# The memory's norm behind its transposes, and the rotary angles later, in a two-layer encoder trunk

### What is the reference?

```python
def rms_norm(x, g):
    y = xf * lax.rsqrt(jnp.mean(xf * xf, axis=-1, keepdims=True) + EPS)
    return (y * g.astype(jnp.float32)).astype(x.dtype)

mem_n = rms_norm(mem, g_mem)                        # 256 memory rows of 1024, once
for l in range(DEPTH):                              # 2 layers
    h = rms_norm(x, g_mix[l])
    qa, ka, va, cq, ckv, kr, qm, gates = split(h @ w_in[l])
    y_a = window_gqa(rotary(qa), rotary(ka), va)
    y_b = latent_attention(cq, ckv, kr, ...)
    kv = (mem_n @ w_mem_kv[l]).reshape(b, n_mem, 2, M_HEADS, M_HEAD_DIM)
    k, v = kv[:, :, 0], kv[:, :, 1]                 # memory's keys and values
    y_m = attention(qm, k, v)
    x = x + (gated sum of the three, each @ w_branch) @ w_out[l]
    x = x + (dense SwiGLU in layer 0, top-2-of-8 experts in layer 1)
```

### What does the change do?

The norm of the memory is taken apart. The raw memory is turned as soon as it is loaded. `g_mem` is loaded as 8 rows of 128 by a DMA that ScalarE issues, TensorE turns it to one column per block, and the two halves of the split of `memT` multiply by it. The rstd is made later. VectorE writes it on a diagonal (`mem_diag`), TensorE multiplies by ones (`rstd_rows`) to get it along the columns of every partition, VectorE copies it to `mem_rows`, and `keys_out`, which moves from ScalarE to VectorE, multiplies the keys by it. `values_out` multiplies by it per partition. The first chunk of keys is projected in an order that asks for the lo part of the weights last (`first_keys`). `reduced_angles` moves behind the split of the first chunk of `qa`. POOL makes the mask and loads positions and frequencies first, and loads the gain of layer 0 before the small vectors. `mem_rows` is spilled and loaded back too. In layer 0 ScalarE takes the sine (`ACT.Sin`) behind the split of `hT`, and VectorE makes layer 1's keys, `keys_out(1)`, between the splits of two chunks of the dense layer.

```diff
     transposed(("memT",))
+    psum(("mem_rows",), 0)
@@ SyncE @@
-            sp.dma_start(gain[:, :], A["g_mem"].partition_broadcast(P)).then_inc(mem_gain_loaded, 16)
             for key in mixer_chunks(0):
                 load(key)
+                if key == ("qa", 0, 3):
+                    wait_read(sp, ("mem_rows",))
+                    sp.dma_start(rows_spill, mem_rows[:, :]).then_inc(mem_saved, 16)
...
+                    sp.dma_start(mem_rows[:, :], rows_spill).then_inc(mem_back, 16)
@@ GpSimd, behind the positions and the mask @@
-            rstd_of(0)
...
+            rstd_of(0, mem_rstd)
+            load_gain(1, A["g_mix"][0])
             for l in range(DEPTH):
                 pool.dma_start(g_lat[:, l, 0:Q_RANK], A["g_q_lat"][l].partition_broadcast(P)).then_inc(small_loaded, 16)
...
-            load_gain(1, A["g_mix"][0])
             for l in range(DEPTH):
                 rstd_of(2 * l + 1)
@@ ScalarE @@
+            eng.dma_start(mem_gain_rows[:, :], A["g_mem"].rearrange("(k p) -> k p", p=P)).then_inc(mem_gain_loaded, 16)
+            def mem_hi(i):
+                wait_full(eng, ("memT", i // 2, "area"))
+                for k in range(2 * i, 2 * (i + 1)):
+                    c = TOK * (k % 4)
+                    ins = s.activation(memT_hi[:, k, :], ps[i // 2][:, c:c + TOK], ACT.Copy, scale=mem_gain[:, k:k + 1])
+                ins.then_inc(hi_copied, 1)
...
+            mem_square(0)
+            eng.wait_ge(mem_gain_ready, 1)
+            for i, key in enumerate(opening[0:4]):
+                mem_hi(i)
                 hi_of(key)
+            mem_square(1)
+            hi_of(opening[4])
             eng.wait_ge(x_loaded, 16)
+            eng.wait_ge(meansq_ready, NT)
...
-            keys_out(0)
...
+            for key in opening[5:]:
+                hi_of(key)
@@ VectorE @@
+                for t in range(NT):
+                    ins = v.tensor_scalar(vM[:, l, t, :], area(key)[:, 512 * t:512 * (t + 1)], mem_rstd[:, t:t + 1],
+                                          None, ALU.mult)
+            def keys_out(l):
+                key = ("memk", l)
+                wait_full(eng, key)
+                v.tensor_tensor(kM[:, l, :, :], area(key)[:, :].rearrange("p (h n) -> p h n", h=M_HEADS),
+                                mem_rows[:, :].unsqueeze(1).to_broadcast([P, M_HEADS, TOK]),
+                                ALU.mult).then_inc(psum_free[areas[key]], 1)
...
-            norm(0, normed, normed)
+            for t in range(NT):
+                norm_mean(0, t)
+            lo_of(opening[4])
...
+            for t in range(NT):
+                eng.wait_ge(rstd_ready, t + 1)
+                v.tensor_scalar(mem_diag[:, t, :], ident[:, :], mem_rstd[:, t:t + 1], None, ALU.mult).then_inc(norm_done, 1)
+            lo_of(opening[5])
             wait_full(eng, ("memT", 1, "area"))
             norm(1, x, normed)
-            for key in opening[6:] + mixer_chunks(0)[0:2]:
+            lo_of(opening[6])
+            wait_full(eng, ("mem_rows",))
+            v.tensor_copy(mem_rows[:, :], area(("mem_rows",))[:, 0:TOK]).then_inc(psum_free[0], 1)
+            wait_read(eng, ("mem_rows",))
+            keys_out(0)
+            for key in opening[7:] + mixer_chunks(0)[0:1]:
                 lo_of(key)
+            reduced_angles()
@@ TensorE @@
-            keep_busy(27, ps[3][:, 0:P])
+            keep_busy(5, ps[3][:, 0:P])
+            pe.wait_ge(mem_gain_loaded, 16)
+            nc.tensor.transpose(ps[2][:, 0:KD], mem_gain_rows[:, :], ident[0:KD, 0:KD]).then_inc(mem_gain_turned, 1)
+            keep_busy(2, ps[3][:, 0:P])
             transposes(("memT",), 0)
-            keep_busy(7, ps[3][:, 0:P])
-            for c in range(4):
+            keep_busy(8, ps[3][:, 0:P])
+            first_keys()
+            for c in range(1, 4):
...
                     mem_values(l, c)
+                    if l == 0 and c == 0:
+                        rstd_rows()
```

More of the change, by code:

```diff
@@ L481, in trunk_kernel @@
         zero_rows = sb("zero_rows", [P, D])
+        mem_rows = sb("mem_rows", [P, TOK])
+        mem_diag = sb("mem_diag", [P, NT, P])
+        mem_ones = sb("mem_ones", [P, P])
+        mem_gain_rows = sb("mem_gain_rows", [KD, P])
         ffn.close()
         mem_spill = [nc.dram_tensor(f"mem_spill{i}", (P, KD * TOK), F32, kind="Internal").ap() for i in range(2)]
+        rows_spill = nc.dram_tensor("rows_spill", (P, TOK), F32, kind="Internal").ap()
         mixer.close()
@@ L1017, in transposed, with mem_square @@
                     transposed_part(name, a, dst)
-            for t in range(NT):
+            eng.dma_start(mem_gain_rows[:, :], A["g_mem"].rearrange("(k p) -> k p", p=P)).then_inc(mem_gain_loaded, 16)
[5 more added lines that the diff above has]
+                ins.then_inc(hi_copied, 1)
+            def mem_square(t):
                 eng.wait_ge(mem_loaded[t], 16)
@@ L1361, in norm_apply @@
                 eng.wait_ge(rstd_ready, NT * n + t + 1)
[L1362 to L1365, removed]
+                eng.wait_ge(gain_loaded, 16 * n)
                 v.scalar_tensor_tensor(dst[:, t, :], src[:, t, :], rstd[:, t:t + 1], gain[:, :],
@@ L1446, in reduced_angles @@
                 v.tensor_scalar(r, r, PI_BELOW, -PI_BELOW, ALU.min, ALU.max).then_inc(angles_ready, 1)
-            norm(0, normed, normed)
+            v.memset(mem_ones[:, :], 1.0).then_inc(mem_ones_ready, 1)
+            eng.wait_ge(mem_gain_turned, 1)
+            v.tensor_copy(mem_gain[:, :], ps[2][:, 0:KD]).then_inc(mem_gain_ready, 1)
+            eng.wait_ge(mem_gain_ready, 1)
             for i, key in enumerate(opening[0:4]):
-                lo_of(key)
[L1451 to L1454, removed]
+                eng.wait_ge(hi_copied, tl.after("hi_copied", ("memT", i)))
+                for k in range(2 * i, 2 * (i + 1)):
+                    c = TOK * (k % 4)
+                    ins = v.scalar_tensor_tensor(memT_lo[:, k, :], ps[i // 2][:, c:c + TOK], mem_gain[:, k:k + 1],
+                                                 memT_hi[:, k, :].bitcast(F32), ALU.mult, ALU.subtract)
+                ins.then_inc(hT_split, 1)
+                lo_of(key)
+            for t in range(NT):
+                norm_mean(0, t)
+            lo_of(opening[4])
+            eng.wait_ge(constants, 3)
+            for t in range(NT):
+                eng.wait_ge(rstd_ready, t + 1)
+                v.tensor_scalar(mem_diag[:, t, :], ident[:, :], mem_rstd[:, t:t + 1], None, ALU.mult).then_inc(norm_done, 1)
+            lo_of(opening[5])
             wait_full(eng, ("memT", 1, "area"))
             norm(1, x, normed)
-            for key in opening[6:] + mixer_chunks(0)[0:2]:
+            lo_of(opening[6])
[4 more added lines that the diff above has]
+            for key in opening[7:] + mixer_chunks(0)[0:1]:
                 lo_of(key)
+            reduced_angles()
             for l in range(DEPTH):
                 todo = mixer_chunks(l)
-                done = [2 if l == 0 else 0]
+                done = [1 if l == 0 else 0]
                 def ahead(key, more=3):
@@ L1668, in _ @@
                 if l == 0:
-                    for key in dense_first[2:SPLIT]:
-                        lo_of(key)
+                    lo_of(dense_first[2])
+                    eng.wait_ge(mem_back, 48)
+                    keys_out(1)
+                    lo_of(dense_first[3])
                 if l == 0:
@@ L1932, in transposes @@
                             wait_free(pe, (*name, a, "area"))
-                    pe.wait_ge(norm_done, NT * n + t + 1)
+                    if n:
+                        pe.wait_ge(norm_done, NT * n + t + 1)
+                    else:
+                        pe.wait_ge(mem_loaded[t], 16)
                     for a in range(2):
@@ L1991, in mem_values @@
                                   banks(("memv", l), 512), 2, 512, c == 0, c == 3))
+            def first_keys():
+                key = ("memk", 0, 0)
+                n = slot(key) % SPLIT
+                o = area(("memk", 0))
+                for i, (w, rows) in enumerate(((whi, memT_hi), (whi, memT_lo), (wlo, memT_hi))):
+                    if i == 0:
+                        pe.wait_ge(chunk_hi, chunk_no(key, 0) + 1)
+                        pe.wait_ge(hi_copied, tl.after("hi_copied", ("memT", 0)))
+                    elif i == 1:
+                        wait_piece(("memT",), 0)
+                    else:
+                        wait_chunk(key)
+                    for kk in range(2):
+                        for j in range(4):
+                            ins = mm(o[:, TOK * j:TOK * (j + 1)], w[n][:, 512 * kk + P * j:512 * kk + P * (j + 1)],
+                                     rows[:, kk, :], start=i == 0 and kk == 0 and j % 2 == 0, stop=False,
+                                     skip_group_check=True)
+                used(ins)
+            def rstd_rows():
+                key = ("mem_rows",)
+                wait_free(pe, key)
```

(5 more changed lines are left out.)

43 lines of the change are left out of this document (19 added, 24 removed).

### Where does the old version spend its time?

The page is one execution under the profiler, slowest core; times in us unless marked ns, Lnnn a source line. Parts: engine busy times, 40 slices in busy tenths (PEclk is TensorE's granted clock), DMA queues, the critical chain, the costliest instruction groups (busy, mean ns, idle before and its releaser), DMA issues.

```text
span 1704.8 us, 26590 instructions
## 1 busy us (share of the span) xinstructions
PE 1687.0 (99%) x8763; PEld 1428.0 (84%) x8763; DVE 1336.0 (78%) x1388; ACT 1167.0 (68%) x1361; POOL 69.9 (4%) x91
## 2 busy tenths in 40 slices
PE   9999999999999999999999999999999999999997
PEld 8977889999988877888888888888888888888886
DVE  7675575455457664889999989998899999899998
ACT  6565644444444655578888787787878888887876
POOL 4000000000000000020000000000000000000020
PEclk9999999999999999999999999999999999999999
DMA  9634468666656443699999999999999999999994
GB/s 347 184 109 116 150 226 305 181 194 185 185 161 199 129 114 112 234 377 402 382 364 395 372 377 401 363 386 389 370 388 376 363 404 376 370 396 373 376 351 164
DMA packets 169910, 496.46 MB, mean 291 GB/s; under 512 B 15584, under 2 KB 17680, under 8 KB 169344
## 3 DMA queue, kind: packets, MB, share of 16 engines
q1 hardware_dynamic: 165168, 480.57, 77.9%
q0 software_dynamic: 4688, 15.18, 2.8%
HBM read 482.56 MB, written 13.13 MB: 291 GB/s over the span
## 4 chain that ended last, share of the span: by engine, by line
PE 92%; ACT 3%; DVE 3%; issue 1%; POOL 0%; DVEq 0%; ACTq 0%; POOLq 0%
PE ps L1885 85%; PE ps L2352 1%; ACT probs L1130 1%; PE ps L2161 1%; PE ps L2144 1%; ACT probs L1122 1%; PE ps L2131 1%; PE ps L1946 1%; DVE wlo L1332 1%; DVE row_max L1563 1%; DVE probs L1558 1%; ACT whi L990 1%; PE ps L2133 0%; PE ps L1937 0%; PE ps L2359 0%
## 5 line engine op out<-in xcount | busy, mean ns | idle before, releaser
L1332 DVE TENSOR_TENSOR wlo<-raw,whi 128x1024 fp32r<-128x1024 f32 x767 | 909.4, 1218 | 272.0 <-ACT whi L990 251.9
L990 ACT ACTIVATE whi<-raw 128x1024 fp32r<-128x1024 f32 (+1 forms) x768 | 800.9, 1058 | 322.6 <-PE ps L1885 308.8
L1885 PE MATMUL ps<-whi,xg_hi 128*128 128x512 f32 x896 | 352.0, 393 | 0.0
L1885 PE MATMUL ps<-wlo,xg_hi 128*128 128x512 f32 x896 | 349.0, 390 | 0.0
L1885 PE MATMUL ps<-whi,xg_lo 128*128 128x512 f32 x896 | 348.7, 389 | 0.0
L1885 PEld LDWEIGHTS ps<-whi,xg_hi 128*128 128x128 f32 x896 | 168.2, 188 | 36.3 <-DVE wlo L1332 2.5
L1885 PEld LDWEIGHTS ps<-wlo,xg_hi 128*128 128x128 f32 x896 | 168.2, 188 | 35.2
L1885 PEld LDWEIGHTS ps<-whi,xg_lo 128*128 128x128 f32 x896 | 168.3, 188 | 34.0
L1885 PE MATMUL ps<-whi,actm_hi 128*128 128x512 f32 x448 | 175.9, 393 | 0.0
L1885 PE MATMUL ps<-wlo,actm_hi 128*128 128x512 f32 x448 | 174.7, 390 | 0.0
L1885 PE MATMUL ps<-whi,actm_lo 128*128 128x512 f32 x448 | 174.4, 389 | 0.0
(11 more groups left out here) (324 smaller groups left out, 2171.8 us busy)
## 6 DMA issues: line engine op xcount, KB each, us to landing
raw<-in_w_down_exp SPq DMA_DIRECT2D x216, 512.0 KB, 6.3
raw<-in_w_gate_exp SPq DMA_DIRECT2D x210, 512.0 KB, 5.7
raw<-in_w_up_exp SPq DMA_DIRECT2D x120, 512.0 KB, 5.7
raw<-in_w_in SPq DMA_DIRECT2D x72, 512.0 KB, 3.7
vM<-in_w_up_exp SPq DMA_DIRECT2D x56, 512.0 KB, 5.6
kM<-in_w_up_exp SPq DMA_DIRECT2D x48, 512.0 KB, 5.6
raw<-in_w_gate_dense SPq DMA_DIRECT2D x28, 512.0 KB, 4.0
raw<-in_w_up_dense SPq DMA_DIRECT2D x28, 512.0 KB, 4.4
```

Source lines behind the costliest of these rows:

```text
L990: s.activation(whi[n % SPLIT][:, 0:w], raw[tile(key)][:, 0:w], ACT.Copy).then_inc(chunk_hi, 1)
L1332: v.tensor_tensor(wlo[n % SPLIT][:, 0:w], raw[tile(key)][:, 0:w], whi[n % SPLIT][:, 0:w].bitcast(F32), ALU.subtract).then_inc(chunk_split, 1)
L1885: ins = mm(o, lhsT, rhs, start=start and i == 0, stop=stop and i == 2, skip_group_check=True)
```

### How fast was the old version?

| | |
|---|---|
| median of 3 runs | 1707.51 us (1707.24 to 1707.63) |
| the profiled execution, its own time | 1706.55 us |
| its span, first to last instruction | 1704.8 us |
| TensorE busy | 1687.0 us, 99% |
| VectorE busy | 1336.0 us, 78% |
| ScalarE busy | 1167.0 us, 68% |
| GpSimd busy | 69.9 us, 4% |
| DMA | 496.46 MB, mean 291 GB/s |

### Did it help?

About level: a run takes 0.22% more time than it did.

The changed kernel takes 1711.25 us (median of 17 runs, 1710.32 to 1711.8) against 1707.44 us before (17 runs, 1706.57 to 1708.65). The ratio is 1.0022, 95% interval 1.0015 to 1.0028: it is slower by 3.8 us. That lies just above the 3.4 us (1710.9) from which the prediction counts the kernel as slower, to which it gave 0.35. The forecast was 1710.3 in a range from 1706.5 to 1713.0. The profiled execution took 1710.96 us with a span of 1709.2.

The account below looks back on a forecast made before the run. TensorE bounds the kernel, but VectorE's list would now set `qa`: norm of `x` at 26.7 + 13.0 + 0.3 - 37.24 gives +2.8 us, on 1707.5 makes 1710.3 us; range 1706.5 to 1713.0.

Parts of the forecast that it names:

- The front: Opening up to the keys: without the `g_mem` broadcast and norm applications, TensorE starts the keys 4.3 us earlier, near 8.6.
- The wait of the transposes: TensorE, before turning `x`, waits from 26.3 to 30.8, 4.5 us, for VectorE's copy of `mem_rows` behind the norm.
- The gain: Layer 0's gain, issued by POOL behind `mem_diag` at about 18.1, takes 8.6 us; the norm of `x` starts at 26.7.
- the forecast's own case: Whole opening: norm of `x` starts between 25.4 and 27.9, giving 1709.0 to 1711.5 us; chance 0.45.
- the six units: Loads of 512 KB from first keys to first values: 1.29 us each, 7.8 in all, so values land at 15.4.
- The addition for the two spills: In the gain's load: up to 2.6 us, half of the spills' 5.2, on top of the earlier 7.8.
- case B: Gain lands early, so POOL's 23.4 sets the norm of `x`: change of -0.5 us, 1707.0; chance 0.20.
- VectorE's list behind the norm: From the start of the norm of `x` through copy, `keys_out`, splits, angles and `hT_lo` to `qa`: 13.0 us.
- The second chunk's 0.3: `qa`'s second chunk waits for three more pieces and a split, 3.0 us against 2.74: another 0.3 us.
- The angles: `reduced_angles`, 4.81 us on VectorE, now ahead of `hT_lo`; before, it stood ahead of the norm, where VectorE had time.
- rival D: TensorE's clock falls in the gap before the transposes; first 8 us at half rate, 2.3 us net, 1712.6; chance 0.13.
- Rival C: VectorE's list does not bind and the 4.3 us of earlier start arrive at the end: 1703.2; chance 0.07.

Follow-up runs that it names:

- e6: Changed kernel with `mem_rows` copied ahead of the two applications of the norm of `x`: 1711.04 us.
- e2: Changed kernel with the angles made in VectorE's idle stretch, between the means and applications of the norm of `x`: 1711.44 us.
- e1: Changed kernel with the gain of layer 0 loaded by POOL at once, without its wait: 1709.75 us.
- e5: Kernel before, with only the angles moved behind the split of `qa`'s first chunk and the sine behind `hT`: 1711.36 us against 1707.48.
- e4: Changed kernel with both the angles in VectorE's idle stretch and TensorE kept busy in its gap: 1709.40 us.
- e9: e8 with the angles' second part behind `hT_lo`'s four pieces and two splits, and two more chunks rounded ahead of the sine: 1705.76 us against 1707.31 before.
- e3: Changed kernel with 16 products of the identity in TensorE's gap before the transposes of `x`, to hold the clock: 1710.75 us.
- e7: Changed kernel with the gain loaded at once and the angles cut in two, seven steps early, the rest ahead of the split of `qa`'s first chunk: 1706.50 us.
- e8: e7 with `mem_rows` copied between the two applications of the norm of `x`: 1706.33 us against 1707.48 for the kernel before.

### Why was the prediction right?

**The front** saved less than forecast, which cost nothing. The keys were to start near 8.6; the first products of `first_keys` stand near 10.0 in the trace, 2.9 us ahead of 12.92. The first chunk of keys landed at 1.71 + 6.0 = 7.7, as forecast (7.6). What I had not counted is that TensorE's own transposes of the memory now fall into its slow start. The last 12 of them take from 5.49 to 8.05, 7 records in each microsecond from 5 to 8 against 12 in each of the next two. ScalarE's first copy waits for them until 8.14, and since this copy stands ahead of the rounding of the first chunk, that ends only at 9.9. TensorE reached the end of the values at 28.0, where 26.3 was forecast, and the wait that follows hid all of this. Taking `keep_busy` away was priced at nothing; no run tests that by itself.

**The wait of the transposes** is the step that the sum rests on, and it came as described: TensorE stands 4.0 us (forecast 4.5), ended by VectorE's `mem_rows`. e6 adds that this wait does not decide by itself: without it, a later one of 3.10 us takes its place.

**The gain** landed at 27.9, and the norm of `x` started at 28.01, where 26.7 was forecast. That is just outside the 25.4 to 27.9 that the forecast's own case allowed. The term that was too small is the date at which POOL issues the gain, 20.0 and not 18.1. Of these 1.9 us, 1.2 are the landing of the first values at 16.6 (15.4 forecast): the six units took (16.6 - 7.7) / 6 = 1.48 us each, not 1.29. Some 0.3 us are POOL's second rstd, which took 1.56 us where the first took 0.56 and held up the second diagonal. In e2, where it took no longer than the first, the gain was issued 1.93 us after the start of the split of the first values, against 2.26 here. Another 0.3 us pass from the end of the diagonals (19.7) to POOL's issue, for which the sum had no term. The landing took 7.9 us and not 8.6. The addition for the two spills had no ground: the 7.8 us of before were measured beside them too, since SP issued them at 18.16 and 18.55, and that gain was on its way from 16.16 to 24.0.

e1 shows that the gain's wait was a cost by itself. In case B, a gain that lands early, POOL's queue would bound the norm as described, but at 24.72 + 0.57 = 25.3 and not at 23.4, since POOL comes to its rstd of `x` only at 24.72 in the changed kernel. In e1, where POOL issues the gain ahead of everything, the bound is another: the landing of the values, through ScalarE, VectorE and POOL.

**VectorE's list behind the norm** was forecast at 13.0 us and takes 41.04 - 28.01 = 13.03. The second chunk's 0.3 measured 0.2: it follows the first after 2.97 us, not 2.74. The norm's start, 28.01 - 26.7 = 1.3 us later than forecast, therefore covers the whole miss of the forecast, which is 1.0 us between the medians (1711.25 - 1710.3). The 0.3 us between the two are less than what one profiled execution can tell.

**The angles.** e5 prices their move alone at 3.9 us in the median, where its sum gave 3.3. e4 and e9 show that they did not have to stand at this place.

**The clock**, rival D, happened as well: it fell in the gap, the transposes took 3.49 us, and TensorE came to `qa` at 41.0, in the same tenth of a microsecond as VectorE. The prediction had room for 1.7 us of loss behind VectorE, and (41.00 - 32.02) - 7.24 = 1.7 us were lost, so this case and the forecast gave one time. Case D had put 4 us on it, from 8 us of work at half rate; TensorE worked at half rate for 3.2 us. e3 and e4 show the tie. In e2, where it worked so for 5.6 us, 2.7 us were lost, and the clock decided. The prediction had also named records at half rate behind the gap as a sign that it is wrong. The sign came, and the forecast's time held because the loss happened to equal what VectorE's list hid. That the two coincide is luck; that VectorE's list alone brings `qa` to 41.0 is not, as e3 shows, where the clock stays up, the norm starts at 28.32 and `qa` at 41.37.

**Rival C**, the front carried through, was right in mechanism and rightly held against the list in the diff. But it named an earlier norm or the angles' place as alternatives, and the runs show that it needs both: with the gain early alone `qa` is at 38.63 (e1), with the angles moved and the clock kept up alone at 39.72 (e4). e9 has both, with `mem_rows` copied between the norm's tiles besides. It brought 1.6 us in the median, 2.55 by the date of `qa`, of the 4.3 that I had put on it, since the front saved only 2.9.

### What carries over to other kernels?

When an opening is tightened, follow every wait that the moved work used to release. Here the load of another vector was tied to a buffer that the change no longer read, and this tie held the norm of `x` back by 3.6 us, more than the 2.9 us that the front saved. Work that is taken off a path is best put behind what the bounding engine waits for, not ahead of it: the angles cost 3.9 us ahead of `hT_lo` (e5), and with their second part behind it, from 42 us on (e9), TensorE waits no more than 0.2 us at a time up to 90 us. Even in an idle stretch they are not free if others wait for what follows: their first part made the norm some 0.5 us later in e7 and e8. Where undoing one cause changes nothing, test it together with the other limit before calling it harmless, since two limits can end at the same moment.

### What did the runs show of the hardware?

**A power of one column on POOL took three times as long beside a split on VectorE.** The timeline of POOL in the changed kernel, first the one that began alone, and below it the second one of the norm of `x` in the kernel before:

```profile
17.28 0.56 POOL L875 TENSOR_TENSOR mem_rstd<-meansq,power 128x1 f32<-128x1 f32 x1 [12.31 <-DVE meansq L1380]
...
17.82 1.56 POOL L875 TENSOR_TENSOR mem_rstd<-meansq,power 128x1 f32<-128x1 f32 x1
```

```profile
27.33 1.55 POOL L861 TENSOR_TENSOR rstd<-meansq,power 128x1 f32<-128x1 f32 x1 [0.57 <-DVE meansq L1357]
```

The second ended at 19.4, 0.4 us behind VectorE's split from 17.74 to 18.97, whose two inputs are both in SBUF. The one of before ran beside VectorE's first tile of the norm of `x`, from 27.19 to 28.47, which also reads two tensors in SBUF, and ended 0.4 us behind it as well. In both, VectorE's instruction had begun about 0.1 us before. In e2 that split began at 17.66, when the second power was already running, and the two powers took 1.08 us together (from 16.75). The Trainium skill ("SBUF — State Buffer", Who interferes with whom) says that a VectorE instruction with two SBUF inputs contends with a GpSimd instruction that reads SBUF; these rows agree.

**TensorE's clock** fell to 1.2 GHz in a gap of 4.0 us (the changed kernel) and in one of 4.4 us (e2). It stayed at 2.4 GHz in gaps of 3.1 us (e6), 2.8 us (e1) and 2.15 us (e5). It was down from 31.8 to 35.2 in the changed kernel and from 30.7 to 37.5 in e2, with TensorE at work without a pause for the last 3.2 and 5.6 us of that. Why it took so much longer in e2, behind a gap only 0.4 us longer, is open.
